# The final norm of block 1 and the first norm of block 2 from one pass over x

**Profile.** One profiled execution on the slowest core, in us unless ns is written; L12 is line 12 of the kernel. 1 busy time (PEld: TensorE's weight loads), 2 busy tenths in 40 slices (PEclk: granted clock), 3 DMA queues, 4 the chain that ended last, 5 costly groups with the idle time before them and its releaser, 6 DMA issues.

```text
span 2487.1 us, 44944 instructions
## 1 busy us (share of the span) xinstructions
PE 2289.8 (92%) x19043; PEld 2067.2 (83%) x19043; DVE 1600.5 (64%) x2429; ACT 1177.9 (47%) x1713; POOL 0.2 (0%) x4
## 2 busy tenths in 40 slices
PE   7889788999999888889999989999989999999998
PEld 7569788999976788888998979998978888887776
DVE  6537776687772687576875756555755554477886
ACT  5234534455552354355554435444434443356665
POOL 0000000000000000000000000000000000000000
PEclk9999898999999999899998979999978999999999
DMA  5664333355457533243653415563412455578895
GB/s 204 226 250 160 114 107 114 127 197 195 143 181 265 185 119 111 93 161 128 204 188 110 136 51 179 182 190 129 136 35 102 169 181 184 195 248 325 321 331 196
DMA packets 118635, 427.06 MB, mean 172 GB/s; under 512 B 13345, under 2 KB 16161, under 8 KB 118305
## 3 DMA queue, kind: packets, MB, share of 16 engines
q1 hardware_dynamic: 116016, 421.81, 49.5%
q10 hardware_dynamic: 2416, 2.37, 0.3%
HBM read 423.08 MB, written 1.05 MB: 171 GB/s over the span
## 4 chain that ended last, share of the span: by engine, by line
PE 75%; DVE 15%; ACT 5%; issue 3%; DMA 2%; SPq 0%; ACTq 0%; DVEq 0%
PE bank L790 74%; DVE w_low L2235 5%; DVE arena L2267 4%; DVE arena L2276 2%; DMA ring<-in_weights 1%; ACT w_high L1713 1%; DVE y_mix L2267 1%; DVE arena L2748 1%; DVE arena L2273 1%; PE bank L1599 1%; ACT arena L1986 1%; DVE small L2746 0%; DVE arena L2286 0%; DVE arena L2271 0%; ACT arena L1931 0%
## 5 line engine op out<-in xcount | busy, mean ns | idle before, releaser
L2235 DVE TENSOR_TENSOR w_low<-ring,w_high 128x1024 fp32r<-128x1024 f32 x700 | 823.3, 1220 | 159.4 <-ACT w_high L1713 159.0
L1713 ACT ACTIVATE w_high<-ring 128x1024 fp32r<-128x1024 f32 x700 | 700.3, 1051 | 166.2 <-PE bank L790 159.3
L790 PE MATMUL bank<-u_high,w_high 128*128 128x256 f32 x2576 | 745.9, 290 | 34.9 <-DVE u_low L2267 24.0
L790 PE MATMUL bank<-u_low,w_high 128*128 128x256 f32 x2576 | 737.3, 286 | 0.0
L790 PE MATMUL bank<-u_high,w_low 128*128 128x256 f32 x2576 | 736.5, 286 | 0.0
L790 PEld LDWEIGHTS bank<-u_high,w_high 128*128 128x128 f32 x2576 | 502.1, 195 | 48.3 <-issue 40.0
L790 PEld LDWEIGHTS bank<-u_low,w_high 128*128 128x128 f32 x2576 | 501.8, 195 | 0.1
L790 PEld LDWEIGHTS bank<-u_high,w_low 128*128 128x128 f32 x2576 | 500.9, 194 | 0.0
L790 PE MATMUL bank<-arena 64*64 64x64 f32 (+5 forms) x4456 | 245.1, 252 | 76.9 <-issue 20.1
L790 PEld LDWEIGHTS bank<-arena 64*64 64x64 f32 (+2 forms) x4456 | 215.0, 156 | 115.1 <-issue 60.6
L2267 DVE TENSOR_TENSOR arena<-arena 128x256 f32<-128x256 f32 (+3 forms) x218 | 141.8, 666 | 46.7 <-ACT arena L2030 21.3
(11 more groups left out here) (294 smaller groups left out, 3068.6 us busy)
## 6 DMA issues: line engine op xcount, KB each, us to landing
ring<-in_weights SPq DMA_DIRECT2D x534, 512.0 KB, 4.5
ring<-in_moe SPq DMA_DIRECT2D x264, 512.0 KB, 5.3
const<-in_const SPq DMA_DIRECT2D x1, 2619.0 KB, 16.7
out<-x_res ACTq DMA_DIRECT2D x2, 512.0 KB, 3.0
x_res<-in_x SPq DMA_DIRECT2D x1, 512.0 KB, 5.0
x_res<-in_x ACTq DMA_DIRECT2D x1, 512.0 KB, 5.5
const<-in_par ACTq DMA_DIRECT2D x1, 462.0 KB, 3.4
params<-in_par ACTq DMA_DIRECT2D x1, 247.0 KB, 10.3
```

The lines of the kernel that those rows point to most:

```text
L790: return pe.matmul(out, lhsT, rhs, start=start, stop=stop, skip_group_check=loose)
L1713: act.activation(WH[:, ORDER.slot[cut], :], weights("s", cut), Copy).then_inc(s_hi, 1)
L2235: dve.tensor_tensor(WL[:, b, :], weights("s", cut), WH[:, b, :].bitcast(f32), SUB).then_inc(s_lo, 1)
```

**Timings so far.**

- median of 3 runs: 2488.91 us (2483.47 to 2493.6)
- profiled execution: 2488.56 us, span 2487.1 us
- TensorE matmuls (PE) busy: 2289.8 us, 92%
- VectorE (DVE) busy: 1600.5 us, 64%
- ScalarE (ACT) busy: 1177.9 us, 47%
- chain that ended last: PE 75%, DVE 15%, ACT 5%, issue 3%, DMA 2%
- granted TensorE clock, 1300 to 1323 us: 1.00
- ... 1323 to 1334 us: 0.63
- ... 1334 to 1345 us: 0.59
- ... 1345 to 1360 us: 1.00

**Task.**

```python
def rms_norm(x, g):
    return x * lax.rsqrt(jnp.mean(x * x, axis=-1, keepdims=True) + 1e-6) * g

x = rms_norm(h, norm_final_g)                            # end of block 1
h = rms_norm(x, norm_mix_g[layer]) * (1.0 + sc1) + sh1   # start of block 2
x = x + g1 * hybrid_mixer(h, ...)
```

**Modification.** The squares of `X` are summed once, against two columns: 1/1024, and the square of the final norm's weight over 1024. From the two sums VectorE makes both means: the first plus eps, and eps times that plus the second sum, which stands for the mean square of the normed x with its eps. One root and one reciprocal cover all four columns. The block 2 norm is then taken straight from the old `X` with the product of the two norm weights (`both_scale`), and after its u tiles are split, VectorE writes the new x into `X` from the other root. TensorE spreads both roots, that of u first, into banks 6 and 5. The weight columns are made in layer 1 of block 1, ahead of its feed-forward; the modulation vectors are worked out ahead of the means. A wait on the last x tile is added before the swaps in the linear attention of layer 0.

```diff
@@ -353,11 +353,22 @@
...
+    "both_pe":
+        "sums spread1 spread0",
+    "both_act":
+        "root",
+    "both_dve":
+        "-2 weights -2 means inverse x0 x1 x2 x3 x4 x5 x6 x7",
...
@@ -489,6 +496,10 @@
     router = sb("router", KT * EXPERTS)
     x_sb = sb("x_res", KT * T)
     rstd = sb("rstd", 2)
+    both = sb("both", 2 * KT + 4 + KT)
+    both_weights = both[:, 0:2 * KT].rearrange("p (k n) -> p k n", n=2)
+    both_rstd = both[:, 2 * KT:2 * KT + 4]
+    both_scale = both[:, 2 * KT + 4:]
     steady = sb("steady", 4)
     mean_weight, eps, unused, plain_one = (steady[:, n:n + 1] for n in range(4))
     small = sb("small", 512)
@@ -837,6 +848,25 @@
                              k == KT - 1, True)
                 if k == KT - 1:
                     ins.then_inc(*R.pe.mark("sum"))
+
+        def both_sums(K, R):
+
+            pe.wait_ge(*K.dve("weights"))
+            for k in range(KT):
+                pe.wait_ge(*R.act(f"sq{k}"))
+                for a in TWO:
+                    ins = mm(psum[7][:, 2 * a:2 * a + 2], sq[:, k, a * P:(a + 1) * P], both_weights[:, k, :],
+                             k == 0 and a == 0, k == KT - 1, True)
+            ins.then_inc(*K.pe.mark("sums"))
+
+        def both_spread(K):
+
+            pe.wait_ge(*K.dve("inverse"))
+            for n, bank in ((1, 6), (0, 5)):
+                for a in TWO:
+                    ins = mm(psum[bank][:, a * P:(a + 1) * P], both_rstd[:, 2 * n + a:2 * n + a + 1].to_broadcast([P, P]),
+                             c_("ident"), True, True)
+                ins.then_inc(*K.pe.mark(f"spread{n}"))
 
         def spread_roots(R):
             pe.wait_ge(*R.dve("inverse"))
@@ -1379,6 +1409,8 @@
                         ins.then_inc(*L.pe.mark(f"sc{par}{n}"))
 
             def swapped(n):
+                if layer == 0:
+                    pe.wait_ge(*of_both.dve(f"x{KT - 1}"))
                 for m in range(4):
                     ins = mm(half(5 + m // 2, m), c_("swap64"), (rq, rk)[n][:, m, :], True, True)
                 ins.then_inc(*L.pe.mark(f"swapped{n}"))
@@ -1679,13 +1711,14 @@
             merge(G, B, of_ffn[layer], layer)
             feed_forward(of_conv[layer], of_add[layer], ORDER.layer1(layer) + ORDER.FEED, FF_GROUPS,
                          low=of_ffn[layer].dve)
-        squares_sum(of_final[0])
-        spread_roots(of_final[0])
+        both_sums(of_both, of_final[0])
+        both_spread(of_both)
         pe.wait_ge(s_par2, 16)
         for layer in range(LAYERS):
             L, s0 = of_lin[layer], ORDER.layer2(layer)
-            squares_sum(of_mix2[layer])
-            spread_roots(of_mix2[layer])
+            if layer:
+                squares_sum(of_mix2[layer])
+                spread_roots(of_mix2[layer])
             one, two = j_2[layer][0:2]
             begin(of_mix2[layer].dve, [(one.s, half(one.bank, 0), True), (one.s + 1, half(one.bank, 1), False),
                                        (two.s, half(two.bank, 0), True)])
@@ -1738,6 +1771,10 @@
                 for end in st.ends():
                     act.wait_ge(*end)
 
+        def both_root(K):
+            act.wait_ge(*K.dve("means"))
+            act.activation(both_rstd, both_rstd, Sqrt).then_inc(*K.act.mark("root"))
+
         def squares(R, ready, ahead=lambda k: None):
             act.activation(unused, eps, Sqrt).then_inc(*R.act.mark())
             for k in range(KT):
@@ -1745,8 +1782,9 @@
                 act.activation(sq[:, k, :], X[:, k, :], Square).then_inc(*R.act.mark(f"sq{k}"))
                 if ahead(k) is not None:
                     high_to(ahead(k))
-            act.wait_ge(*R.pe("sum"))
-            act.activation(rstd[:, :], mean_of(R)[:, 0:2], Sqrt, bias=eps).then_inc(*R.act.mark("root"))
+            if R is not of_final[0]:
+                act.wait_ge(*R.pe("sum"))
+                act.activation(rstd[:, :], mean_of(R)[:, 0:2], Sqrt, bias=eps).then_inc(*R.act.mark("root"))
 
         def first_squares(R):
             act.activation(unused, eps, Sqrt).then_inc(*R.act.mark())
@@ -2201,9 +2239,11 @@
             feed_forward(of_conv[layer], s0 + ORDER.FEED, FF_GROUPS, layer, ahead=True,
                          rotary=of_tables if layer else None)
         squares(of_final[0], lambda k: of_add[1].dve(f"x{k}"))
+        both_root(of_both)
         for layer in range(LAYERS):
             L, s0 = of_lin[layer], ORDER.layer2(layer)
-            squares(of_mix2[layer], lambda k: of_add2.dve(f"x{k}") if layer else of_final[0].dve(f"normed{k}"))
+            if layer:
+                squares(of_mix2[layer], lambda k: of_add2.dve(f"x{k}"))
             act.wait_ge(*of_mix2[layer].dve("modulated"))
             rms(of_mix2[layer], lambda k: mod[:, k:k + 1])
             plain(j_2[layer], s0 + ORDER.FEED2 - 1)
@@ -2328,6 +2368,29 @@
                     low(R, k - 1, un, add_of)
             for k in range(KT) if R is of_ffn2[-1] else (KT - 1,) if out is un else ():
                 low(R, k, un, add_of)
+
+        def both_means(K):
+
+
+            d, sums = K.dve, psum[7][:, 0:4].rearrange("p (a n) -> p n a", n=2)
+            tt(d, both_scale, norms[:, 0:KT], mod[:, KT:2 * KT], MUL)
+            dve.wait_ge(*K.pe("sums"))
+            ts(d, both_rstd[:, 0:2], sums[:, 0, :], 1e-6, None, ADD)
+            prior(d)
+            stt(d, both_rstd[:, 2:4], both_rstd[:, 0:2], 1e-6, sums[:, 1, :], MUL, ADD, "means")
+            dve.wait_ge(*K.act("root"))
+            recip(d, both_rstd, "inverse")
+
+        def both_norms(K, R):
+            dve.wait_ge(*K.pe("spread1"))
+            for k in range(KT):
+                stt(R.dve, un[:, k, :], X[:, k, :], both_scale[:, k:k + 1], psum[6][:, 0:T], MUL, MUL, f"normed{k}")
+                if k:
+                    low(R, k - 1, un, lambda k: mod[:, k:k + 1])
+            low(R, KT - 1, un, lambda k: mod[:, k:k + 1])
+            dve.wait_ge(*K.pe("spread0"))
+            for k in range(KT):
+                stt(K.dve, X[:, k, :], X[:, k, :], norms[:, k:k + 1], psum[5][:, 0:T], MUL, MUL, f"x{k}")
 
         def first_squares(R):
             d = R.dve
@@ -3132,16 +3195,24 @@
             branch_c(C, B, G, Fill(j_side[layer]), layer, s0 + ORDER.FEED - 1)
             merge(G, B, layer)
             rms(of_ffn[layer], lambda k: par1(layer, "norm_ffn", k))
+            if layer:
+                tt(of_both.dve, both_weights[:, :, 1], norms[:, 0:KT], norms[:, 0:KT], MUL)
+                prior(of_both.dve)
+                ts(of_both.dve, both_weights[:, :, 1], both_weights[:, :, 1], 1.0 / D, None, MUL)
+                dve.memset(both_weights[:, :, 0], 1.0 / D).then_inc(*of_both.dve.mark("weights"))
             feed_forward(of_conv[layer], of_add[layer], s0 + ORDER.FEED, FF_GROUPS, layer, ahead=True,
                          rotary=of_tables if layer else None)
-        rms(of_final[0], lambda k: norms[:, k:k + 1], out=X)
         dve.wait_ge(s_par2, 16)
+        modulation(of_mix2[0], 0)
+        both_means(of_both)
         for layer in range(LAYERS):
             L, s0 = of_lin[layer], ORDER.layer2(layer)
             if layer:
                 dve.wait_ge(*of_add2.dve(f"x{KT - 1}"))
-            modulation(of_mix2[layer], layer)
-            rms(of_mix2[layer], lambda k: mod[:, 8 + k:9 + k], lambda k: mod[:, k:k + 1])
+                modulation(of_mix2[layer], layer)
+                rms(of_mix2[layer], lambda k: mod[:, 8 + k:9 + k], lambda k: mod[:, k:k + 1])
+            else:
+                both_norms(of_both, of_mix2[layer])
             plain(j_2[layer], s0 + ORDER.FEED2 - 1)
             linear_attention(L, Fill(j_2side[layer]), layer, s0 + ORDER.FEED2 - 1)
             joined(L)
```

More of the change, by code:

```diff
@@ L355 @@
         "-3 read -1 product hidden",
-    "mix2_pe":
+    "both_pe":
[4 more added lines that the diff above has]
+        "-2 weights -2 means inverse x0 x1 x2 x3 x4 x5 x6 x7",
+    "mix2_act":
+        "high0 high1 high2 high3 high4 high5 high6 high7",
+    "mix2_dve":
+        "-2 modulated normed0 normed1 low0 normed2 low1 normed3 low2 normed4 low3 normed5 low4 normed6 low5 "
+        "normed7 low6 low7",
+    "mix3_pe":
         "sum spread",
-    "mix2_act":
+    "mix3_act":
         "-1 sq0 sq1 sq2 sq3 sq4 sq5 sq6 sq7 root high0 high1 high2 high3 high4 high5 high6 high7",
-    "mix2_dve":
+    "mix3_dve":
         "-2 modulated inverse normed0 normed1 low0 normed2 low1 normed3 low2 normed4 low3 normed5 low4 "
@@ L417 @@
         "sum0 sum1 x0 x1 x2 x3 x4 x5 x6 x7",
-    "final1_pe":
-        "sum spread",
     "final1_act":
-        "-1 sq0 sq1 sq2 sq3 sq4 sq5 sq6 sq7 root",
-    "final1_dve":
-        "inverse normed0 normed1 normed2 normed3 normed4 normed5 normed6 normed7",
+        "-1 sq0 sq1 sq2 sq3 sq4 sq5 sq6 sq7",
     "final2_pe":
@@ L733, in build @@
     of_conv = [[stage("conv", layer * FF_GROUPS + j) for j in range(FF_GROUPS)] for layer in range(LAYERS)]
-    of_mix2, of_lin = (
-        [stage(name, layer) for layer in range(LAYERS)] for name in ("mix2", "lin"))
```

(2 more changed lines are left out.)

**Effect.** The kernel needs nearly the same time, 0.32% less.

The changed kernel took 2480.63 us (median of 20 runs), against 2488.96 us before (20 runs): ratio 0.9968, 95% interval 0.9958 to 0.9979, or 5.2 to 10.5 us less.

A forecast was written before the change was run, and what follows sets the result against it. The prediction saw a serial chain through all engines, two norms before block 2's first projection, as the bound. Removing 9.91 us and adding 0.45 us left about 9.45 us less: 2479.5 us, range 2473 to 2486.

The forecast's parts named there:

- The sum: Between the two norms: 9.91 us of second pass removed, about 0.45 us added for the means, net about 9.45 us less.
- Two columns for the price of one: In the remaining sums on TensorE: summing against two columns should cost what summing against one costs.
- Modulation and scale in time: Ahead of block 2's first projection: the modulation vectors and the scale should be ready about when the sums end.
- Writing x behind u: On VectorE: writing x, 3.22 us, moves off the chain to behind u; w_low starts about 8.5 us after the first projection.
- the bubble: In block 2's first projections: TensorE waits 0 to 1 us for the fourth weight unit, delivered near 9.7 us.
- What the prediction feared: At the first projections: x's write holds TensorE 3.22 us, low clock lasts 83 more entries, 7.6 us; together 10.8 us, 2490.3 us.

**Why the prediction was right.**

**Main cause.** The second pass of squares, sums, root, reciprocal and spread stood on a serial chain on which TensorE's projections wait. Without it, the stretch from the end of the first sums to the first projection fell from 13.46 to 3.93 us, and the kernel from 2488.96 to 2480.63 us. With the squares and sums alone put back, the stretch took 11.39 us and the ratio to before was 1.0002 (0.9986 to 1.0017); with the whole pass back, 13.27 us and 1.0007 (0.9993 to 1.0022). The squares and sums are therefore most of it: 7.46 of 9.53 us. A second root, reciprocal and spread alone added 1.65 us to the stretch.

**The sum.** The prediction took 9.91 us off the chain, added 0.45 us for the means, and had 9.45 us left. In the trace the root began 0.44 us after the sums ended, and 9.53 us were left. The median moved by 8.33 us, the interval is 5.2 to 10.5 us, and both the 9.4 us forecast and the chain's 9.53 us lie in it. What was forecast at 2479.5 us came at 2480.63 us. That the two lie within 1.1 us is in part luck: the interval is 5.3 us wide, and the kernel before itself had a median of 2488.96 us beside the changed kernel and of 2486.13 us beside the variants.

**Two columns for the price of one.** The prediction gave the sums with two columns the cost of those with one. At the lower clock the same 32 entries took 6.97 us with one column (before) and 7.00 us with two (squares and sums put back): it held.

**Modulation and scale in time.** The prediction had them ready about when the sums end. The scale began at 1319.43 us and the sums ended at 1319.45 us: it held, here with nothing to spare, since three w_low operations (low parts of split weights) stand ahead of them on VectorE. Where the sums ran slower, with a second write of x put in front of u, the scale began 1.88 us before they ended.

**Writing x behind u.** The prediction said that writing x, 3.22 us, moves from the chain to behind u, the normed input of the projections. Before, only the first of its eight tiles stood on the chain, 0.49 us; the others were written while TensorE summed, so the 9.91 us, counted from that first tile to the first tile of the second norm, rightly hold it alone. The prediction had w_low begin about 8.5 us after the first projection and TensorE wait 0 to 1 us for the fourth weight unit (block of split weights). w_low began 8.29 us after it. From the first projection to the first small copy out of PSUM it took 20.15 us, against 19.97 us before, and in the chain of the changed kernel TensorE ran through from the first projection for 44.30 us. So the bubble came out at the lower end, none. That the write belongs behind u, once the second sums are gone, is shown too: a second write put in front lengthened the stretch by 3.09 us, nearly the 3.22 us that eight writes take.

**What the prediction did not see.** It took the clock around the stretch as given: 4.02 us for the first sums, and projections slow for as long as before. Neither is fixed. In the profiles of the kernel before, the changed one and its four variants the first sums took 3.71 to 5.58 us, by when the clock fell. The clock came back 2.91 us after the first projection before and 3.54 us after it in the changed kernel. These are the rows of busy time by stretch (from and to in us, length, then busy time and instructions of PE, PEld, DVE, ACT and POOL, granted clock, DMA share, GB/s), first before, for the second sums and the projections at either clock:

```profile
1329.46:1336.42 6.96, 6.96 (x32) 6.87 (x32) 2.51 (x9) 2.60 (x7) 0.00 (x0) 0.50 0.05 17
1340.05:1342.96 2.91, 2.91 (x14) 2.91 (x15) 2.91 (x8) 1.79 (x4) 0.00 (x0) 0.50 0.00 0
1342.96:1360.00 17.04, 17.04 (x117) 12.91 (x116) 8.62 (x12) 8.49 (x11) 0.00 (x0) 1.00 0.49 155
```

Then in the changed kernel, for its only sums and the projections at either clock:

```profile
1315.75:1319.45 3.70, 3.69 (x32) 3.61 (x32) 3.63 (x7) 1.99 (x7) 0.00 (x0) 1.00 0.44 139
...
1323.38:1326.92 3.54, 3.54 (x16) 3.54 (x17) 3.54 (x10) 2.15 (x5) 0.00 (x0) 0.50 0.02 5
1326.92:1343.50 16.58, 16.58 (x114) 12.46 (x113) 10.94 (x18) 8.14 (x10) 0.00 (x0) 1.00 0.46 159
```

At half the clock, 0.63 us more would cost about 0.3 us, an estimate from these rows; the copy came 0.18 us later, 20.15 against 19.97 us. What the prediction feared, that the write of x would hold TensorE for all its length and the low clock last through 83 more entries, did not come true. The second sums cost 7 us rather than 4 us because they ran at the lower clock (0.50 granted, 1.2 GHz): with squares and sums put back alone, the same 32 entries took 3.97 us in the first pass, almost all at 2.4 GHz, and 7.00 us in the second. About 3 us of the gain are thus a slow stretch avoided and not work that was dear in itself.

**Open.** The kernel with two roots and one pass of sums took 0.9993 of the time before (0.9977 to 1.0010), where its stretch, 1.65 us longer than the changed kernel's, would give about 0.9974. Six of its ten runs lay at 2472 to 2481 us and four at 2488 to 2490 us; why wasn't found.

**What to carry to other kernels.**

Where one norm follows another, look at the time between the last sum and the first projection behind them. Statistics of the second that follow from the first by a weighted sum cost one more column here and saved a serial pass of 9.5 us. Write what no one waits for behind what the next matmul waits for, and check that the operations it pushes back, here w_low, still come before they are needed. To credit a change of a few microseconds, measure between two events around it: the two profiles differed by 15.7 us, and 6.89 us of that lay ahead of the change. Let the second event lie where the clock is back: a write of x put in front of u lengthened the stretch by 3.09 us, but the way from the first x tile to the first copy out of PSUM by 6.06 us.

**What the runs showed of the hardware.**

TensorE can be busy all the time and stay at the lower clock. During the second sums that were put back, the profile shows it busy 6.00 of 6.00 us with matmuls of two columns, and the granted clock stayed at 0.50; it rose to 1.00 only 5.03 us into the projections of 256 columns that followed. Before, with one column, it was busy 6.96 of 6.96 us at 0.50. The Trainium skill says on its page "TensorE: Matmul & The Clock Gate", section "What's actually happening", that "the default state is throttled, and activity releases the throttle". The trace agrees for the projections, during which the clock rose; in these sums it shows a busy engine and no release.

The time from the first projection to full clock differed much between kernels: 2.91 us before, 3.54 us with the change, 3.74 us with two roots, 5.03 us with the sums put back, 5.47 us with the whole pass put back, and 6.07 us with a write in front of u, where TensorE stood nearly idle (0.80 of 4.20 us busy) just ahead of it.

Most of the time of a small VectorE operation does not go by its columns: the second mean (2 columns) took 0.16 us, a tile of u (256 columns) 0.48 us.

```profile
1319.70 0.16 DVE L2316 SCALAR_TENSOR_TENSOR both<-both,bank 128x2 f32<-128x2 f32 x1
...
1323.14 0.48 DVE L2316 SCALAR_TENSOR_TENSOR arena<-x_res,both,bank 128x256 f32<-128x256 f32 x1
```

An estimate from the two is 0.15 us for each operation and 1.3 ns for each column. The Trainium skill, page "VectorE: DVE Perf Modes", section "The TRN2 errata — SBUF-src ops pay a fixed extra latency per instruction", says that VectorE operations that read SBUF pay a fixed extra cost per instruction. These two durations agree with a fixed part; as both operations read PSUM as well, they do not show where it comes from.
